# Output projection of a two-layer encoder: its five pieces in another order, and the first token tile's transposes behind all of them

### Which function is being tuned?

```python
D_MODEL, SEQ, DEPTH = 1024, 256, 2
N_EXPERTS, TOP_K, EXPERT_HIDDEN = 32, 2, 512      # 4 groups of 8 experts
for l in range(DEPTH):
    h = rms_norm(x, norm_mix[l])
    proj = h @ w_in[l]                             # q, k, v of two attentions, and gates
    o_diff = diff_attention(...)                   # (1, 256, 512)
    o_win = window_attention(...)                  # (1, 256, 512)
    gate_diff, gate_win = jnp.split(jax.nn.sigmoid(gates), 2, axis=-1)
    merged = gate_diff * (o_diff @ w_branch_diff[l]) + gate_win * (o_win @ w_branch_win[l])
    x = x + merged @ w_out[l]                      # the output projection
    x = x + hier_moe(rms_norm(x, norm_ffn[l]), w_router_group[l], b_router_group[l],
                     w_router_expert[l], b_router_expert[l],
                     w_exp_gate[l], w_exp_up[l], w_exp_down[l])
return rms_norm(x, norm_final)
# hier_moe: router logits h @ w_router choose one group, then two of its experts, for each token;
# an expert is (silu(x @ w_gate) * (x @ w_up)) @ w_down, all in float32
```

### Which lines change?

The second and third piece change places: first the first 512 columns of both token tiles, then the other 512 of tile 0 and of tile 1 (in two halves). The eight transposes of tile 0's `h`, which stood between the third and the fourth piece, stand behind the fifth. The load of the second half of expert 1's up matrix, into the place of the first 512 columns, now waits for two pieces rather than three. ScalarE's squares of tile 0 wait for the third piece's addition rather than the second's (a tile's other column half is now the third piece); tile 1's still wait for the fifth. PSUM banks are given by piece number, as before.

```diff
-PIECES = [(0, 0, 512), (0, 512, 512), (1, 0, 512), (1, 512, 256), (1, 768, 256)]
+PIECES = [(0, 0, 512), (1, 0, 512), (0, 512, 512), (1, 512, 256), (1, 768, 256)]
 ADDS_MIX = len(PIECES)
...
-                sp.wait_ge(wout_done, l * ADDS_MIX + 3)
+                sp.wait_ge(wout_done, l * ADDS_MIX + 2)
                 half_expert(l, 1, 1, 1, slot_in[slot_of(1, 1)])
                 sp.wait_ge(wout_done, l * ADDS_MIX + ADDS_MIX)
                 half_expert(l, 1, 2, 1, slot_in[slot_of(1, 2)])
...
                 for i in range(ADDS_MIX):
-                    if i == 3:
-                        transposes(l, 1, 0)
                     for k in range(OUT_HELD, KD):
                         m = wout(k, i)
                     m.then_inc(wout_done, 1)
+                transposes(l, 1, 0)
                 pe.wait_ge(router_in, l * 32 + 16 * 3)
                 pe.wait_ge(router_pad, 2)
                 router(0)
...
-                    act.wait_ge(x_added, added + (3 if norm else 2) * t)
+                    act.wait_ge(x_added, added + 2 * t)
                     row = x[:, t, :]
...
                 for t in range(TT):
-                    square_row(l, 1, t, l * ADDS_LAYER + (X_LOADED + 2))
+                    square_row(l, 1, t, l * ADDS_LAYER + (X_LOADED + 3))
                     copy_hT(l, t)
```

### What did one profiled run look like?

How to read it: one execution, slowest core, us unless ns; L and a number is a source line. 1 busy time by engine, 2 the same in 40 slices (tenths; PEclk the granted TensorE clock), 3 DMA queues, 4 the chain that set the end, 5 groups by cost and what they waited for, 6 DMA issues and landing times.

```text
span 1259.4 us, 22699 instructions
## 1 busy us (share of the span) xinstructions
PE 955.0 (76%) x10096; PEld 676.2 (54%) x10096; DVE 447.1 (36%) x914; ACT 318.0 (25%) x696; POOL 13.2 (1%) x28
## 2 busy tenths in 40 slices
PE   8999999866666666665799999998655756565575
PEld 6998986543333323342489989865332424232333
DVE  5588773321112111111165888624211111111111
ACT  5468642110000000010164775311010001010001
POOL 1100000000000000000010000000000000000000
PEclk9999999988888788787999999999888778787889
DMA  9963579999999999999998355899999999999996
GB/s 321 368 220 138 215 285 426 426 426 427 427 426 429 424 427 427 428 427 427 402 370 298 119 195 193 346 423 427 426 429 426 428 426 427 426 428 426 427 427 263
DMA packets 60042, 466.72 MB, mean 371 GB/s; under 512 B 4267, under 2 KB 6375, under 8 KB 33571
## 3 DMA queue, kind: packets, MB, share of 16 engines
q1 hardware_dynamic: 58354, 459.64, 88.8%
q0 software_dynamic: 1584, 5.55, 1.5%
HBM read 464.10 MB, written 1.07 MB: 369 GB/s over the span
## 4 chain that ended last, share of the span: by engine, by line
DMA 52%; PE 43%; ACT 2%; DVE 2%; issue 1%; SPq 1%; DVEq 0%
DMA store<-in_w_exp_up_dram 49%; PE psT L932 11%; DMA store<-in_w_in_dram 3%; PE psT L958 2%; PE psA L840 2%; PE psT L840 2%; PE psT L841 2%; PE psT L842 2%; PE psA L841 2%; PE psA L842 2%; PE psA L1039 1%; PE psA L1040 1%; PE psA L1041 1%; PE psS L1118 1%; PE psS L881 1%
## 5 line engine op out<-in xcount | busy, mean ns | idle before, releaser
L932 PE MATMUL psT<-store,hT 128*32 128x256 f32 x2048 | 153.7, 466 | 110.7 <-DMA store<-in_w_exp_up_dram 110.7
L932 PE MATMUL psT<-store,gain_mix 128*32 128x256 f32 x1792 | 138.2, 473 | 118.6 <-DMA store<-in_w_exp_up_dram 109.6
L2063 DVE TENSOR_TENSOR store<-moe,psT 128x128 f32<-128x128 f32 x64 | 24.0, 375 | 509.5 <-ACT moe L1595 509.4
L932 PEld LDWEIGHTS psT<-store,hT 128*32 128x32 f32 x2048 | 87.0, 133 | 174.3 <-issue 153.9
L932 PEld LDWEIGHTS psT<-store,gain_mix 128*32 128x32 f32 x1792 | 76.0, 135 | 178.0 <-issue 160.1
L958 PE MATMUL psT<-store 128*32 128x256 f32 x2112 | 128.0, 383 | 52.6 <-DVE store L2065 40.7
L1595 ACT ACTIVATE moe<-psT 128x128 f32<-128x128 f32 x64 | 17.7, 277 | 516.0 <-PE psT L932 508.1
L958 PEld LDWEIGHTS psT<-store 128*32 128x32 f32 x2112 | 64.4, 109 | 117.3 <-DVE store L2065 73.0
L1613 ACT ACTIVATE gain_ffn<-psT 32x256 f32<-32x256 f32 x124 | 46.2, 373 | 207.0 <-PE psT L958 206.2
L2092 DVE COPY gain_ffn<-psT 32x256 f32<-32x256 f32 x124 | 52.6, 424 | 104.8 <-PE psT L958 103.9
L840 PE MATMUL psA<-hT_hi_r,gate_hi_r 128*128 128x256 f32 x256 | 74.4, 291 | 2.3 <-DVE ring_r L1747 1.1
(11 more groups left out here) (367 smaller groups left out, 1477.9 us busy)
## 6 DMA issues: line engine op xcount, KB each, us to landing
store<-in_w_exp_gate_dram SPq DMA_DIRECT2D x62, 2048.0 KB, 33.0
store<-in_w_exp_up_dram SPq DMA_DIRECT2D x60, 2048.0 KB, 37.9
store<-in_w_exp_down_dram SPq DMA_DIRECT2D x56, 2048.0 KB, 39.1
store<-in_w_in_dram SPq DMA_DIRECT2D x16, 2048.0 KB, 25.4
store<-in_w_exp_down_dram SPq DMA_DIRECT2D x16, 1024.0 KB, 8.3
store<-in_w_out_dram SPq DMA_DIRECT2D x4, 2048.0 KB, 7.9
store<-in_w_exp_up_dram SPq DMA_DIRECT2D x6, 1024.0 KB, 5.1
store<-bias_scratch POOLq DMA_DIRECT2D x2, 2304.0 KB, 16.1
```

The source lines that it names most:

```text
L932: m = pe.matmul(psT[SLOTS * g:SLOTS * (g + 1), b, 0:2 * P], x_cols(k), gu[:, :, k, g * P:(g + 1) * P], start=(k == 0), stop=(k == KD - 1))
L2063: dve.tensor_tensor(hid_rows, by_row(sg[:, :]), by_row(psT[:, e % 2, P:2 * P]), ALU.mult).then_inc(hid_ready, 1)
```

### How fast was the old version?

| | |
|---|---|
| measured, median of 3 | 1261.42 us |
| profiled execution, its own time | 1261.16 us |
| its span in the profile | 1259.4 us |
| PE busy | 955.0 us (76%) |
| VectorE / ScalarE busy | 447.1 us (36%) / 318.0 us (25%) |
| DMA | 466.72 MB, mean 371 GB/s; 420 to 429 GB/s in the slices of the experts' stretches |
| last three slices of the output projection, layer 0 | about 174 to 183.5 us |
| the same, layer 1 | about 796 to 806 us |
| issues of loads in layer 0, start us | 180.44 (1 MB), 183.53 (1 MB), 183.90 (2 MB), 185.17 (2 MB), 189.33 (1 MB), 197.07 (1 MB) |

### What did the forecast say?

The prediction took the stream of weights to bound the experts' stretches; a 1.0 us lead against a router some 1.6 us late summed to about +0.4 us per layer, 1262.2 us, 8 times in 10 within 1259.8 to 1264.6 us.

### What happened to the run time?

The edit cost 0.61% of the run time.

The changed kernel took 1269.01 us (median of 4, 1267.08 to 1271.40) against 1261.54 us (median of 4) for the kernel before: a ratio of 1.0061, 95% interval 1.0049 to 1.0073. It is slower by 7.5 us. Four further executions on another occasion gave 1265.73 us (1265.45 to 1269.79), against 1261.04 us: 1.0047, interval 1.0029 to 1.0065.

What follows compares the result with a forecast made beforehand.

Steps and rivals of the forecast that it cites:

- the stream of weights is the bound where the change acts: Experts' stretches: the weight loads bound them, DMA being 52% of the last-ending chain, without a gap from 184 us on.
- The gain of the earlier loads: Before the experts: expert 1's up half issued about 2 us earlier, 3 MB about 1.1 us earlier; stream some 1.0 us ahead.
- the gain would turn into a gap: Near 199 us: backlog ends about 198.9, new load's data start at 200.2; stream 0 to 0.8 us later per layer.
- The lateness of the router: Router starts about 184.9 rather than 183.33 us; everything to the experts slides some 1.6 us, their load from 197.07 to 198.7.
- two workings: Tile 0's copies end about 184.9 us, reckoned 2.7 us after the transposes' start or 3.7 us after the squares start.
- The price of that lateness: Stream behind the load waiting for expert 0's first half: 0 to 0.8 us later per layer, about +0.4 us each.
- the data flow 1.5 us behind their issue: Load waiting for expert 0's first half: issued at 198.7 us, its data start some 1.5 us later, at 200.2.
- the 1.3 us of slack in the forecast: Kernel before, at the load issued at 197.07 us: the backlog of earlier loads was taken to last to 199.9 us.
- a stop of TensorE costs only its own length: Ahead of the router: TensorE idles and everything to the experts slides by some 1.6 us, with no further cost counted.
- the two layers' prices simply add: Whole kernel: about +0.4 us in each of two layers, giving 1262.2 us, no measurable change.
- The strongest way to slower: The next issue (204.6 us) also runs dry, each layer pays the router's whole 1.6 us: 1264.6 us; chance of slower 0.18.

Runs made afterwards that it cites:

- the first trace: The first profiled execution of the unaltered changed kernel, against the kernel before: 1270.44 us, span 1268.2 us (+8.8 us).

### Why was the prediction wrong?

The forecast was 1262.2 us, no measurable change, within 1259.8 to 1264.6 us. The kernel took 1269.01 us, and 1265.73 us on the second occasion.

**The cause of the outcome.** The change makes the router late, because ScalarE squares the first token tile later and copies its transposed rows only behind that. TensorE stops 1.61 us ahead of the router, the experts start 1.8 us late in each layer, the load that waits for the first expert comes after the stream of weights has run dry, and the lost time is not made up, as that stream sets the end and runs at 427 GB/s with and without the change once the experts run. Behind the stop TensorE's clock can fall to half, which makes the experts later still: by 7.1 us in layer 1 of one traced execution. The proof is the kernel before with nothing changed but two useless squares ahead of those copies: TensorE stops 1.67 us, the clock falls, and the median is 1267.68 us against 1261.25 us, 6.4 us more; all eight executions of the changed kernel have a median of 1267.3 us, 6.1 us more. What in detail makes up these 6 us is known only in part: around the experts' starts the stream lost 1.8 to 4.5 us in the two layers together in every trace but the slowest (9.0 us), and the rest is taken up below.

**That the stream of weights is the bound where the change acts** was right. DMA is 50% of the chain that ended last (52% before), and the time followed the stream: over the 60 us around the experts' start of layer 1 it moved 325 GB/s rather than 381, which is 7.9 us at 427 GB/s, of 8.8 us in all.

**The gain of the earlier loads** (one 2 us, 3 MB 1.1 us earlier, the stream 1.0 us ahead) was right in kind and nearly in size: they were issued at 178.43 and 182.64 us rather than 180.44 and 183.53, 2.0 and 0.9 us earlier, and at 197 us the stream was 0.9 us ahead (counted here and below by when the same amount of data had been moved). That the gain would turn into a gap was right too.

**The lateness of the router** (start at about 184.9 us, the experts' load at 198.7) was right: 185.10 and 198.90 us. One of its two workings misread a row, without effect: the copies end 182.83 us, 2.56 us after the transposes' start at 180.27, not 2.7.

**The price of that lateness** (0 to 0.8 us a layer, 0.4 in the middle) was the first step that failed, and it was mis-sized. With the clock up, layer 0 lost 1.1 us for experts 1.8 us late. The forecast gave the stream a gap of 1.3 us, from 198.9 to 200.2 us, against a lead of 1.0. In the trace the load issued at 198.90 us left 199 to 202 us at 213 GB/s where 431 flowed before, and turned the lead of 0.9 us into 0.7 us behind, a gap of 1.6 us. A second dip, to 352 GB/s at 208 to 210 us, which the forecast had only in its way to slower, took it to 1.1 us behind. That the data flow 1.5 us behind their issue came from no row; in layer 1, where nothing else was left to move, the load issued at 829.49 us brought 106, 262 and 418 GB/s in the three microseconds from 830 us on, as much as a full rate from 1.7 us behind the issue. With the transposes moved alone and the experts 1.0 us late, the layers lost 1.0 and 0.8 us, so the 1.3 us of slack in the forecast (a load issued at 197.07 us and flowing at 198.6, against a backlog to 199.9) were hardly there. The kernel whose stop was filled with products, with the clock up ahead of both layers' experts, still took 1265.85 us, 4.6 us over the kernel before: that is the late router without the clock, and the larger part of the typical loss.

**That a stop of TensorE costs only its own length** was the second step that failed; the forecast wrote that TensorE idles and did not ask what its clock does then. In both traces of the changed kernel the stop is 1.61 us in each layer. After it the granted clock stayed at 1.00 once, fell for 3.4 us twice, and fell for 17.1 us once. A fall of 3.4 us made the experts 1.1 us later (2.9 rather than 1.8), the one of 17.1 us 7.1 us later (8.9 rather than 1.8). With the stop filled there was no fall ahead of the experts in either of two kernels traced. What the falls cost in time is an estimate: the changed kernel's eight executions have a median of 1267.3 us and reach 1271.40, the seven with the stop filled a median of 1265.85 us and reach 1266.46, which makes some 1.5 us in the typical execution and about 5 in the worst. The typical figure is weak: with the stop filled and the early load issued as late as before, four executions took 1265.14 to 1267.91 us, and the changed kernel traced with a short fall in both layers took 1265.45 us, no more than with the stop filled. The Trainium skill, "TensorE: Matmul & The Clock Gate", section "What's actually happening", says that "the default state is throttled, and activity releases the throttle". The traces agree in part: the granted clock is 1.00 with the stop filled and 0.52 without it (817 to 827 us of the first trace), but it stayed at 1.00 behind the same stop in layer 0, and at half through those 10 us although TensorE was busy for 9.91 of them.

**That the two layers' prices simply add** did not hold in most kernels. The losses around the experts' starts sum to 9.0 of 8.8 us in one trace of the changed kernel and 4.1 of 4.1 in the other, but in all five other variants 1.0 to 2.3 us are missing: 3.1 of 5.2 us in the kernel with the stop filled, 1.8 of 4.1 us with the transposes moved alone. The traces show where the rest arises. With the transposes moved alone the stream was 0.6 to 0.8 us behind that of the kernel before from 255 to 590 us, 1.7 us at 793 us, ahead of layer 1's router, 2.6 us at 853 us and 2.8 at 1200; its last load landed 4.2 us later (1247.20 rather than 1243.03 us). So 1.0 us came between the layers and 1.4 us at the very end. With the stop filled it was 1.1 us behind, then 2.4, then 4.5, and 5.2 us at the last load. Part of this is the last load that layer 1 waits for, which ended its place in the chain 2.4 us late with the stop filled (632.0 rather than 629.6 us), while the stream was about 1 us late. Why it comes in some kernels and not in others stays open.

**The strongest way to slower** (1264.6 us, the next issue dry too and each layer paying 1.6 us) had the right mechanism for the late router (the layers lost 1.1 and 2.0 us with the stop filled) and was too small in all, as it left out the clock and what came between the layers.

### What carries over to other kernels?

Where one stream of loads sets the end, look for the load whose issue waits for the work you delay, and take its lateness as lost nearly in full unless the trace shows that more is queued at that issue than the lateness uses up (here the reserve was at most 1.0 us); loads brought forward ahead of it only make the dry stretch longer. An instruction moved behind its neighbours should be followed through every engine that waits for it: here eight transposes of 1.05 us moved behind the pieces made a stop on TensorE, because ScalarE had not yet done its part. A new stop of TensorE is also a question to its clock, to be read from the granted clock behind the stop in more than one trace.

### What did the runs show of the hardware?

The same stop of 1.61 us in the same code had three outcomes for the granted clock: no fall, 3.4 us at half, 17.1 us at half. Stops of 1.67 and 1.68 us in the kernel before with two squares added on ScalarE gave short falls in both layers; stops of 0.83 us gave none in the kernel with the transposes moved alone, but 0.83 us followed by a second stop of 1.04 us gave short falls in both layers. In the first trace the clock stayed at half through 17 us in which TensorE was busy almost all the time, with small products and transposes (8.00 of 8 us, 9.91 of 10), and was back at 1.00 when the experts' products ran (827 to 831 us). The kernel before, without the stop, stays within 2 us in all its executions, the changed one within 6 us (1265.45 to 1271.40). The long fall goes with the longer of its two traced executions, but not all of the spread is shown to be the clock's: with the transposes moved alone nine executions spread over 4.0 us, and the traced one has no fall ahead of the experts.

A load issued at 829.49 us, when the transfers had been at or near rest since 825 us, brought 0 GB/s up to 830 us, then 106, 262 and 418 GB/s in one microsecond each: the stream needed about 3 us to be back at its rate.
